# Moving the softmax normalisation from VectorE to ScalarE in all attentions of a two-model fp32 kernel

## The edit

VectorE only adds the sink where there is one and computes the reciprocal of the row's sum. ScalarE scales the probabilities by it, in its step j just after the exponential of item j, for item j-1. A semaphore `inverse_ready` is new.

```diff
+                def normalise(j):
+                    groups = items[j][0]
+                    act.wait_ge(sems["inverse_ready"], at.up("inverse_ready"))
+                    w = 2 * S // groups
+                    for g in range(groups):
+                        p = p_tile[:, j % 2, g * w:(g + 1) * w]
+                        ins = act.activation(p, p, ACT.Copy, scale=small[:, j % 2, 6 + g:7 + g])
+                    ins.then_inc(sems["pn_ready"], 1)
+                    n.up("pn_ready")
...
                     if j < len(items):
                         soft(j)
+                    if 1 <= j < len(items) + 1:
+                        normalise(j - 1)
                     if j == len(items) and not high:
                         warm()
                     if j >= 3:
...
                 def normalise(j):
                     groups, _, sink, _, _ = items[j]
                     dve.wait_ge(sems["p_ready"], at.up("p_ready"))
-                    w = 2 * S // groups
                     st = small[:, j % 2, :]
                     if sink is not None:
                         step(dve.tensor_tensor(st[:, 4:4 + groups], st[:, 4:4 + groups], st[:, 8:8 + groups], ALU.add))
-                    step(dve.reciprocal(st[:, 6:6 + groups], st[:, 4:4 + groups]))
-                    for g in range(groups):
-                        p = p_tile[:, j % 2, g * w:(g + 1) * w]
-                        ins = dve.tensor_scalar(p, p, st[:, 6 + g:7 + g], None, ALU.mult)
-                    ins.then_inc(sems["pn_ready"], 1)
-                    n.up("pn_ready")
+                    dve.reciprocal(st[:, 6:6 + groups], st[:, 4:4 + groups]).then_inc(sems["inverse_ready"], 1)
```

More of the change, by code:

```diff
@@ L369, in program @@
                  "row_ready", "spread_done", "qk_normed", "rot_done", "qk_ready",
-                 "s_done", "nb_ready", "p_ready", "pn_ready", "pt_done", "pt_ready", "o_done", "o_hi", "o_ready",
+                 "s_done", "nb_ready", "p_ready", "inverse_ready", "pn_ready", "pt_done", "pt_ready", "o_done", "o_hi", "o_ready",
                  "ln_ready", "diff_ready", "lev_exp", "lev_ready", "gram_done", "a_copied", "hat_diff", "hat_exp", "hat_ready",
```

## The computation

```python
def _sdpa(q, k, v):                      # first stack: 8 heads of 128
    s = jnp.einsum('bkgqd,bkld->bkgql', q, k, preferred_element_type=jnp.float32) * (HEAD_DIM ** -0.5)
    p = jax.nn.softmax(s, axis=-1)
    return jnp.einsum('bkgql,bkld->bkgqd', p.astype(v.dtype), v)
...
        # second stack: 4 causal heads ...
        sc = jnp.where(causal[None, None], sc, -jnp.inf)
        p = jax.nn.softmax(sc, axis=-1).astype(v.dtype)
...
    # ... and 4 sliding-window heads with a sink logit in the row's sum
    p = jax.nn.softmax(jnp.concatenate([sc, sink], axis=-1), axis=-1)[..., :-1].astype(v.dtype)
```

## The kernel as it stood

| what | value |
|---|---|
| time, median of 3 (lowest to highest) | 3207.57 us (3206.63 to 3210.48) |
| profiled execution, its own time | 3205.98 us |
| span of the profiled execution | 3204.2 us |
| busy: PE / DVE / ACT | 2922.3 us (91%) / 2205.5 us (69%) / 1511.1 us (47%) |
| chain of work that ended last: PE / DVE / ACT | 63% / 25% / 6% of the span |
| L1828 DVE, the scaling of the probabilities, x80 | 353 ns median; 128x512 x32, 128x256 x48 |
| L1232 ACT, the exponential, x80 | 128x512 x32, 128x256 x48 |
| L1825 DVE, the reciprocal, x56 | 154 ns median |
| TensorE waited for L1828 | 72.9 us, 41 times (weight loads); 50.1 us, 22 times (matmuls) |
| of that, from 2025 to 2132 us | 28.0 us, 14 times; 18.7 us, 9 times |
| VectorE's L1836 waited for ScalarE's L1246, 2025 to 2132 us | 10.6 us, 16 times |
| ScalarE's L1232 waited for VectorE's L1815, 2025 to 2132 us | 62.3 us, 15 times |

### Profiler output for the unedited kernel

The page is one execution under the profiler, slowest core; times in us unless marked ns, Lnnn a source line. Parts: engine busy times, 40 slices in busy tenths (PEclk is TensorE's granted clock), DMA queues, the critical chain, the costliest instruction groups (busy, mean ns, idle before and its releaser), DMA issues.

```text
span 3204.2 us, 56569 instructions
## 1 busy us (share of the span) xinstructions
PE 2922.3 (91%) x21460; PEld 2762.7 (86%) x21460; DVE 2205.5 (69%) x3787; ACT 1511.1 (47%) x3106; POOL 0.2 (0%) x4
## 2 busy tenths in 40 slices
PE   8999979999899988989988899888999889998998
PEld 7998868899889877889978898688899779996998
DVE  6774787677779678766556796878566666556655
ACT  3544334444555523545455553345454455454554
POOL 0000000000000000000000000000000000000000
PEclk8999979899999988989989999899899989998999
DMA  6443324377543223435533422234454315541455
GB/s 250 147 151 112 122 96 140 124 264 267 190 139 123 95 92 106 146 105 181 181 102 115 145 99 93 92 107 156 155 179 157 106 53 177 166 145 53 152 179 169
DMA packets 123166, 451.11 MB, mean 141 GB/s; under 512 B 13728, under 2 KB 15776, under 8 KB 122192
## 3 DMA queue, kind: packets, MB, share of 16 engines
q1 hardware_dynamic: 108704, 393.35, 36.7%
q10 hardware_dynamic: 14256, 54.86, 4.9%
HBM read 447.10 MB, written 1.05 MB: 140 GB/s over the span
## 4 chain that ended last, share of the span: by engine, by line
PE 63%; DVE 25%; ACT 6%; DMA 3%; issue 3%; SPq 0%; ACTq 0%; DVEq 0%
PE lin L492 16%; PE lin L493 15%; PE lin L494 15%; DVE arena L1796 7%; DVE w_lo L1623 5%; PE aux L605 2%; DVE rstd L1644 2%; DMA w_raw<-in_stream 2%; PE lin L542 1%; PE aux L741 1%; ACT w_hi L1053 1%; PE aux L596 1%; PE lin L505 1%; ACT arena L1232 1%; PE lin L508 1%
## 5 line engine op out<-in xcount | busy, mean ns | idle before, releaser
L1623 DVE TENSOR_TENSOR w_lo<-w_raw,w_hi 128x1024 fp32r<-128x1024 f32 x720 | 872.6, 1220 | 420.9 <-ACT w_hi L1053 415.3
L492 PE MATMUL lin<-h_hi,w_hi 128*128 128x256 f32 x3584 | 1046.8, 292 | 46.0 <-DVE w_lo L1623 43.2
L493 PE MATMUL lin<-h_lo,w_hi 128*128 128x256 f32 x3584 | 1031.2, 288 | 0.0
L494 PE MATMUL lin<-h_hi,w_lo 128*128 128x256 f32 x3584 | 1030.1, 287 | 0.0
L1053 ACT ACTIVATE w_hi<-w_raw 128x512 fp32r<-128x512 f32 x1446 | 827.8, 623 | 146.5 <-PE lin L492 91.5
L492 PEld LDWEIGHTS lin<-h_hi,w_hi 128*128 128x128 f32 x3584 | 706.4, 197 | 57.6 <-issue 37.8
L493 PEld LDWEIGHTS lin<-h_lo,w_hi 128*128 128x128 f32 x3584 | 706.2, 197 | 0.4
L494 PEld LDWEIGHTS lin<-h_hi,w_lo 128*128 128x128 f32 x3584 | 704.8, 197 | 0.0
L492 PE MATMUL lin<-s_hi,w_hi 128*128 128x256 f32 x1392 | 407.5, 293 | 16.6 <-DVE w_lo L1623 7.7
L493 PE MATMUL lin<-s_lo,w_hi 128*128 128x256 f32 x1392 | 400.6, 288 | 0.0
L494 PE MATMUL lin<-s_hi,w_lo 128*128 128x256 f32 x1392 | 400.2, 287 | 0.0
(11 more groups left out here) (270 smaller groups left out, 4028.9 us busy)
## 6 DMA issues: line engine op xcount, KB each, us to landing
w_raw<-in_stream SPq DMA_DIRECT2D x723, 512.0 KB, 3.3
a_raw<-in_ada ACTq DMA_DIRECT2D x58, 512.0 KB, 3.3
arena<-in_rows ACTq DMA_DIRECT2D x38, 512.0 KB, 5.4
arena<-in_first SPq DMA_DIRECT2D x2, 2048.0 KB, 19.4
X<-in_tokens SPq DMA_DIRECT2D x2, 1024.0 KB, 14.4
s_f<-in_ada SPq DMA_DIRECT2D x4, 512.0 KB, 10.2
arena<-in_ada SPq DMA_DIRECT2D x4, 512.0 KB, 17.3
arena<-in_const ACTq DMA_DIRECT2D x1, 1856.0 KB, 9.7
```

The costliest lines, as they stand in the source:

```text
L492: used(pe.matmul(o, whi, hi[:, k, :], start=k == 0, stop=False), first)
L493: pe.matmul(o, whi, lo[:, k, :], start=False, stop=False)
L494: mm = pe.matmul(o, wlo, hi[:, k, :], start=False, stop=k == kcs - 1)
L1623: dve.tensor_tensor(w_lo[:, m % SLOTS, :], w_raw[:, m % SLOTS, :], w_hi[:, m % SLOTS, :].bitcast(F32), ALU.subtract).then_inc(sems["lo_rea ...
```

## Measured

New time over old: 1.0135, so slower.

The changed kernel takes 3248.7 us (3246.51 to 3251.42, 4 executions); the kernel before takes 3207.1 us (3204.01 to 3210.48, 4 executions). The ratio is 1.0135, with a 95% interval of 1.0122 to 1.0147: slower by about 42 us, where +25 us was forecast. In the profiled executions the span grew by 43.1 us, from 3204.2 to 3247.3 us.

What follows compares the result with a forecast made beforehand. VectorE, waiting for ScalarE's output copy, bounds the first stack (+14 us), a loop through ScalarE the second (+13 us). Added to 3207.6 us, a little less for overlaps: 3232 us, between 3215 and 3247 us.

Steps and rivals of the forecast that it cites:

- VectorE sets the pace in the first stack, yet gains nothing from less work: First-stack attentions: VectorE loses 0.49 us per item, but its L1836 waits for ScalarE's output copy, coming about 0.6 us later.
- about 1.5 us: First stack, 13 items with L1836 before their fill: VectorE's idle time there grows to this from 0.42 us.
- The size in the first stack, +14 us forecast: First-stack attentions: net +6 us for each of 16 items and about +2 us for the one of 8.
- a little less for overlaps at the ends: Whole kernel: small deduction from 3207.6 + 14 + 13 us, giving 3232 us.
- The second stack, +13 us forecast: Second-stack attentions, eight items in each of two layers: one loop through ScalarE, without fill, makes each item take longer.
- With hand-overs some 3.4 us, or 3.9 us with a sink: Second stack, time per item through the loop after the change, where items followed each other in about 2.7 and 2.9 us.
- The way to a faster kernel, given 0.05: First stack: ScalarE absorbs L1836's wait, saving some 20 us, second stack level: 3188 us; chance 0.05 faster by over 0.2%.

## Looking back

### Why the prediction was right in direction and too small in size

The forecast was +25 us, and the change cost about 42 us. The main cause is the scaling's new place on ScalarE. In the first stack it stands between the exponential and the output copy that VectorE waits for at once; in the second it makes longer the loop that every item has to pass. That costs some 33 us of the 42: with the clock of the second stack's attentions held up by extra TensorE products in both kernels, the medians differ by 32.9 us (executions of 3227.8 to 3237.3 us against 3195.0 to 3203.8 us). In the first stack the order in the list is most of it: with the output copy put ahead of the scaling, its three attentions lost 7.3 us by the trace instead of 23.5 us. The other 9.5 us or so (22.1 - 12.6 us, by the stages of the second stack) come from TensorE's clock, which stayed at 1.2 GHz through most of the second stack's two attentions.

**VectorE sets the pace in the first stack, yet gains nothing from less work: right, and shown.** The step was that the low part of the output waits for a ScalarE copy, which is pushed back by the whole scaling. The wait before the low part grew from 0.42 to 1.55 us in 13 of 16 items ("about 1.5 us" was forecast), and a steady item took 7.79 us instead of 7.18 us. With the output copy put ahead of the scaling, and every engine's work the same, the wait was 0.94 us and the item 7.17 us, though TensorE's mean clock in the attention was 0.81 with either order (0.89 before). The Trainium skill's page "TensorE: Matmul & The Clock Gate" says in its section "Architectural detail: the array is 16× 32×32, not 1× 128×128" that ScalarE and VectorE take their instructions strictly in order. The traces agree: the output copy starts at 2076.08 us, right behind the scaling, in the change, and ahead of it, at 2063.09 us, where it stands ahead of it in the list.

**The size in the first stack, +14 us forecast: too small.** The two attentions of 16 items were put at +6 us each and measured +9.1 and +9.8 us; the one of 8 at +2 us and measured +4.6 us. The steady items are not what was off in the attentions of 16: 0.6 us for each of 13 items was forecast, and the twelve steps from the fourth maximum to the last lost 7.35 us, 0.61 us each. Off were the two ends. The first three items, with no low part ahead of their fill, were to gain 0.49 us each. From the first maximum to the fourth they took 23.60 us before and 24.77 us after in the last of these attentions (2016.23 to 2039.83, 2026.22 to 2050.99 us), so they lost 1.2 us. VectorE came early to a product of the fill and waited for its copy (that wait is 5.0 us in the stage, 2.9 us before, and the added one, of 1.97 us, is just ahead of the fourth maximum). In the first attention of 16 the same stretch neither gained nor lost. The tail, from the last maximum on, was given nothing (the sum even took "a little less for overlaps at the ends") and grew from 8.74 to 10.05 us, and by 1.7 us in the other. In the attention of 8 a steady step lost 0.79 us and the first three lost 1.2 us together: two scalings of 256 stand ahead of the output copy there and push it back by 0.80 us. The scaling itself takes 0.71 us on ScalarE, not the 0.60 us of a plain copy of the same size, but the instruction behind it starts 0.61 us after its start (2075.47 to 2076.08 us), so this hardly moved the sum. The Trainium skill's page "ScalarE: Activation LUTs", section "What ACT_TABLE_LOAD costs", states for an activation with immediate scale and bias 186 ns + 0.833 ns an element, and some 93 ns more for each operand that is read per partition, as this scale is; an estimate from it is 705 ns for 512 elements and 492 ns for 256. The trace agrees: the means are 710 and 496 ns.

**The second stack, +13 us forecast: the loop was right, the clock was left out.** This is the step of the prediction that failed most. Its price for one item, "With hand-overs some 3.4 us, or 3.9 us with a sink", was a sum at the full clock, with transposes of 0.66 us; the lower clock was put at nothing. Where the changed kernel has the full clock, its sink items follow each other in 3.5 to 3.8 us, and with the clock held up in both kernels the two attentions lose 12.6 us. That this comes so near to 13 us is partly chance: of the 6.0 us in the first of them, the seven steps between maxima lose 3.6 us, 0.5 us each where 0.7 to 1.0 us was forecast, and the tail behind the last maximum, which had no term, loses 2.4 us. But in the changed kernel most of the stage, by its mean clock of 0.64 some 27 of 38 us, runs at 1.2 GHz, where TensorE's own 1.11 + 1.97 + 2.07 us make a step of 4.95 us, and the two attentions lose 22.1 us. The profile before had the sign of it: the mean clock of that stage was 0.88. TensorE was busy for 7.42 us of the 10 us ahead of it, in which the heads' rotations are made, at a mean clock of 0.65, and entered the attention at the half level. Before, full speed came back some 7 us into the stage:

```profile
2572.00:2575.00 3.00, 3.00 (x12) 2.23 (x11) 2.49 (x7) 1.69 (x5) 0.00 (x0) 0.54 0.00 0
2575.00:2580.00 5.00, 5.00 (x32) 3.54 (x30) 4.26 (x12) 3.44 (x12) 0.00 (x0) 1.00 0.02 3
```

After the change, where TensorE waited 0.36 and 0.75 us for the scaling in the first steps, it came back only after some 20 us, and it was lost again for the stage's last 7 us, behind waits of 1.07 and 1.81 us for the scaling:

```profile
2607.00:2611.00 4.00, 3.75 (x19) 2.78 (x18) 2.03 (x6) 3.12 (x10) 0.00 (x0) 0.74 0.01 4
2619.30:2626.10 6.80, 5.13 (x23) 3.98 (x22) 0.00 (x0) 3.61 (x7) 0.00 (x0) 0.50 0.00 0
```

That more products beside the rotations and in the first steps bring the full clock back is shown; which of TensorE's gaps holds it down is not. The Trainium skill's page "TensorE: Matmul & The Clock Gate", section "What's actually happening", puts it so: "the default state is throttled, and activity releases the throttle." The clock of 1.00 with extra products in the gaps, against 0.64 without, agrees. Being busy by the profile was not enough by itself here: from 2597 to 2609 us TensorE had no gap and stayed at 0.50.

**The way to a faster kernel, given 0.05:** the low part's wait was to be absorbed. It was not: it stands before all 16 low parts and grew by 16.0 us in one attention.

What stays open: what kept the clock down from 2597 to 2609 us; what exactly makes the tail of the first stack's attentions longer; and why the kernel with the output copy first spreads over 13 us from one execution to the next. The lower clock of its slower executions points at TensorE's clock, but no trace of one of them was looked at. That the 4.6 us lost in the first attention are not seen where the second one starts need not come from the change: the stretch between the two took 679.1 us before and 674.8 us after, but also 674.1 us with the scaling moved in the second stack alone, where this part of the kernel is as before. So it varies by some 5 us from one trace to the next.

### What to carry to other kernels

Moving an operation from the busy engine to the idle one pays only if nothing that the busy engine waits for stands behind the new place in the idle engine's list; look at the next cross-engine wait of the busy engine, and at what it waits for, before counting busy time. In a pipeline without fill, price every step at both levels of TensorE's clock: where the stage is entered at the lower one, a change that lets TensorE wait can go with a longer stay there, and the loss is then larger than the loop alone gives, here 22.1 instead of 12.6 us. A few products that nobody reads, put into gaps ahead of such a stage and in its first steps, tell the two apart, and here they gained 6 us by themselves.

### What the runs showed of the hardware that was not expected

- TensorE can be busy without a gap in the profile (whose matmul ends are modelled) and still stay at the lower clock: here for 12 us in the changed kernel, with scores of 64 to 96 rows, values of 64 columns and transposes.

```profile
2602.00:2607.00 5.00, 5.00 (x18) 3.50 (x17) 1.73 (x5) 3.24 (x10) 0.00 (x0) 0.50 0.00 0
```

  5.00 of 5.00 us busy at a clock of 0.50; the full clock came back at about 2609 us. In the kernel before, scores and transposes ran without a gap from 2570.1 us, and the full clock came at 2574.7 us.
- A ScalarE copy of 128x512 in SBUF with a per-partition scale took 0.71 us, where the copy of the same size out of PSUM without one took 0.60 us; on VectorE the same scaling took 0.49 us. For 128x256 the scaling took 0.50 us on ScalarE and 0.35 us on VectorE. The next ScalarE instruction started 0.61 us after the start of the scaling of 512.
